# A depthwise convolution on TensorE: from four diagonal matmuls to four 32-column matmuls over shifted copies

### Which function is being tuned?

```python
u = causal_depthwise_conv(u_lru, conv_w[l], conv_b[l])
...
def causal_depthwise_conv(x, w, b):
    """x: (B, S, C); w: (CONV_WIDTH, C); b: (C,). y_t = sum_j w[j] x_{t-(W-1)+j} + b."""
    S = x.shape[1]
    xp = jnp.pad(x, ((0, 0), (CONV_WIDTH - 1, 0), (0, 0)))
    y = b
    for j in range(CONV_WIDTH):
        y = y + xp[:, j:j + S] * w[j]
    return y
...
xb = x.reshape(B, S, LRU_BLOCKS, LRU_BLOCK_WIDTH)
r = jax.nn.sigmoid((jnp.einsum('bsgi,gij->bsgj', xb, w_r).reshape(B, S, C) + b_r).astype(jnp.float32))
i = jax.nn.sigmoid((jnp.einsum('bsgi,gij->bsgj', xb, w_i).reshape(B, S, C) + b_i).astype(jnp.float32))
log_a = -LRU_C * r * jax.nn.softplus(-lam.astype(jnp.float32))
...
```

### What does the change do?

SyncE copies each tile of u by four DMA transfers into U4: a group of 32 channels becomes 128 rows, in which row 4c + s holds channel c shifted by s columns. TensorE multiplies each group by a 128x32 matrix (TW, all taps, loaded once), and the four groups write the four partition quarters of one PSUM bank. Slots of the recurrence move by one, SyncE's program in the last part becomes one loop with the copies in it, VectorE takes over the bias of the convolution in iterations 1 to 11 of the last part, and the denominators of the attention use fewer matmuls with the same columns. To make room, the weight buffers go from 6 to 5 and from 10 to 9, and the v bias from two buffers to one.

```diff
-R_U, R_C, R_G, R_X, R_Q, R_S = {}, {}, {}, {}, {}, {}
+R_U, R_4, R_C, R_G, R_X, R_Q, R_S = {}, {}, {}, {}, {}, {}, {}
 for _t in range(32):
-    _a = UNIT_AT[2] + 2 + 72 * (_t // 2) // 10 + 2 * (_t % 2)
-    R_U[_a], R_C[_a + 2], R_G[_a + 4], R_X[_a + 5] = _t, _t, _t, _t
+    _a = UNIT_AT[2] + 2 + 72 * (_t // 2) // 10 + 3 * (_t % 2)
+    R_U[_a], R_4[_a + 1], R_C[_a + 3], R_G[_a + 5], R_X[_a + 6] = _t, _t, _t, _t, _t
     if _t % 2:
-        _q = next((n for n in range(_a + 6, _a + 8) if SLOTS[n][0] == "v"), _a + 6)
-        R_Q[_q], R_S[_a + 8] = _t, _t
+        _q = next((n for n in (_a + 7, _a + 6) if n + 1 not in POINT), _a + 7)
+        R_Q[_q], R_S[_a + 9] = _t, _t
...
-            FIN_G[_at], FIN_R[_at + 1], FIN_W[_at + 1], FIN_B[_at + 2], FIN_M[_at + 4] = _f, _f, _f, _f, _f
+            FIN_G[_at], FIN_R[_at + 2], FIN_W[_at + 2], FIN_B[_at + 3], FIN_M[_at + 5] = _f, _f, _f, _f, _f
...
-NWA, NWB = 6, 10
+NWA, NWB = 5, 9
...
-        DG = sb("DG", [128, 512], BF16)[:]
+        TW = sb("TW", [128, 1024], BF16)[:]
+        U4 = sb("U4", [128, 2048], BF16)[:]
...
+            def taps(t):
+                sp.wait_ge(s_u, t + 1)
+                sp.wait_ge(s_ub, t + 1)
+                if t:
+                    sp.wait_ge(s_cv, t)
+                for g in range(4):
+                    u = Us[t % 2][32 * g:32 * g + 32, UO - 3:UO - 3 + 512]
+                    shifted = bass.AP(u.tensor, u.offset, [list(u.ap[0]), [1, 4], [1, 512]])
+                    sp.dma_start(out=U4[:, 512 * g:512 * g + 512], in_=shifted).then_inc(d_u4, 16)
...
+                if n in R_4:
+                    taps(R_4[n])
...
+            for i in range(32 + LM + 12):
+                n = NS + i
+                if i < 32:
+                    taps(32 + i)
                 if n in FIN_W:
                     write_back(FIN_W[n])
                 if n in FIN_B:
                     spread(FIN_B[n])
                 if n in FIN_G:
...
+                if i == 16:
+                    sp.wait_ge(s_fin, 16)
+                    sp.wait_ge(s_t1, N_ROPE)
+                    sp.wait_ge(s_t2, N_ROPE)
+                    sp.wait_ge(s_S, 96)
+                    for k in range(3):
+                        sp.dma_start(out=bcb[k], in_=bc_d[k]).then_inc(d_bc[k], 16)
+                    for b in range(3):
+                        load_row(b)
+                o = i - 2 - LM - 8
+                if 0 <= o < 32 and o % 2:
+                    b = o // 2
+                    store(b)
+                    if b + 3 < 15:
+                        load_row(b + 3)
+                    if b == 11:
+                        load_row(15)
...
-                for summed in range(2):
-                    for i, (tile, lo, hi, at) in enumerate(parts):
-                        for hh in range(2):
-                            lhs = (hones64 if tile < d else ones64) if summed else VT[u % 2][:, 128 * tile + 64 * hh:128 * tile + 64 * hh + 64]
-                            to = 256 * summed + at
-                            ins = pe.matmul(to_bank[64 * hh:64 * hh + 64, to:to + hi - lo], lhsT=lhs, rhs=P2[:, 512 * hh + lo:512 * hh + hi],
-                                            start=(summed == 0 and i == 0), stop=(summed == 1 and i == len(parts) - 1),
-                                            skip_group_check=True)
+                for i, (tile, lo, hi, at) in enumerate(parts):
+                    for hh in range(2):
+                        pe.matmul(to_bank[64 * hh:64 * hh + 64, at:at + hi - lo],
+                                  lhsT=VT[u % 2][:, 128 * tile + 64 * hh:128 * tile + 64 * hh + 64],
+                                  rhs=P2[:, 512 * hh + lo:512 * hh + hi], start=(i == 0), stop=False, skip_group_check=True)
+                sums = []
+                if (p0 < d) == (p1 < d):
+                    sums += [(hones64 if p0 < d else ones64, 0, 0, 2)]
+                else:
+                    sums += [(hones64 if p0 < d else ones64, 0, 0, 1), (hones64 if p1 < d else ones64, 0, 1, 2)]
+                sums += [(ones64, 1, 0, 2)]
+                for i, (lhs, w, b0, b1) in enumerate(sums):
+                    for hh in range(2):
+                        keyed = P2[:, 512 * hh:512 * hh + 512].rearrange("p (b w t) -> p w b t", w=2, t=128)[:, w, b0:b1, :]
+                        to = to_bank[64 * hh:64 * hh + 64, 256 + 128 * b0:256 + 128 * b1].rearrange("p (b t) -> p b t", t=128)
+                        ins = pe.matmul(to, lhsT=lhs, rhs=keyed, start=False, stop=(i == len(sums) - 1), skip_group_check=True)
...
-                pe.wait_ge(s_u, t + 1)
-                pe.wait_ge(s_ub, t + 1)
-                pe.wait_ge(s_dg, 4 * (t // 4 if t < 32 else t - 24) + 4)
-                for tap in range(4):
-                    ins = pe.matmul(dst[:, 0:512], lhsT=DG[:, 128 * tap:128 * tap + 128], rhs=Us[t % 2][:, UO - 3 + tap:UO - 3 + tap + 512],
-                                    start=(tap == 0), stop=(tap == 3))
+                if t == 0:
+                    pe.wait_ge(d_tw, 16)
+                pe.wait_ge(d_u4, 64 * t + 64)
+                at = 128 * channel(t)
+                for g in range(4):
+                    ins = pe.matmul(dst[32 * g:32 * g + 32, 0:512], lhsT=TW[:, at + 32 * g:at + 32 * g + 32],
+                                    rhs=U4[:, 512 * g:512 * g + 512], start=True, stop=True, skip_group_check=True)
...
-                if 1 <= i < 33:
+                if LM < i < 33:
...
-            def taps(g):
-                ch = g % 8
-                if g:
-                    dve.wait_ge(s_cv, 4 * g if g < 8 else 32 + g - 8)
-                for tap in range(4):
-                    dve.tensor_scalar(out=DG[:, 128 * tap:128 * tap + 128], in0=ident, scalar1=col(C_CW + ch * 4 + tap), scalar2=None,
-                                      op0=ALU.mult).then_inc(s_dg, 1)
+            def read_conv(t):
+                dve.wait_ge(s_cv, t + 1)
+                dve.wait_ge(s_gi, t - 1)
+                dve.wait_ge(s_ic, t - 1)
+                dve.tensor_scalar(out=Ct[t % 2], in0=bank("cv:%d" % t)[:, 0:512], scalar1=col(C_CB + channel(t)), scalar2=None,
+                                  op0=ALU.add).then_inc(s_c, 1)
...
+                if 1 <= i <= LM:
+                    read_conv(t - 1)
...
+            pool.dma_start(out=wu[1], in_=win_d[chunk(("q", 1))]).then_inc(d_q1, 16)
...
+            pool.dma_start(out=TW, in_=tw_d[:, :]).then_inc(d_tw, 16)
...
-    cw = f(conv_w)[0]
+    tw = np.zeros((32, 4, 32, 32), np.float32)
+    tw[np.arange(32), :, :, np.arange(32)] = f(conv_w)[0].reshape(4, 32, 32).transpose(2, 0, 1)
+    tw_l = f(tw.reshape(128, 1024))
```

More of the change, by code:

```diff
@@ L16 @@
 GROUP = {1: 0, 4: 1, 16: 2}
-C_BIN, C_CW, C_CB, C_BR, C_BI, C_LAM, C_FLAG, C_ONE, C_MHALF, NCST = 0, 72, 104, 112, 120, 128, 136, 137, 138, 140
-D_HBIN, D_HBR, D_HBI, D_HSC, D_SC1, D_FBU, D_TMP, D_FBK, NCST2 = 0, 36, 44, 52, 60, 68, 76, 92, 104
-B_ID, B_ONES, B_HONES, NCB = 0, 128, 192, 256
+C_BIN, C_CB, C_BR, C_BI, C_LAM, C_FLAG, C_ONE, C_MHALF, NCST = 0, 72, 80, 88, 96, 104, 105, 106, 108
+D_HBIN, D_HBR, D_HBI, D_HSC, D_SC1, D_FBU, D_FBK, NCST2 = 0, 36, 44, 52, 60, 68, 76, 88
+B_ONES, B_HONES, NCB = 0, 64, 128
 def dil(u):
@@ L87 @@
     _key = (_slot[0], _slot[1])
-    if _key not in WLAST and _key != ("v", 1):
+    if _key not in WLAST and _key not in (("v", 1), ("q", 1)):
         WORDER.append(_key)
@@ L219, in build @@
     bd_d = dt("bd", [128, 1024])
+    tw_d = dt("tw", [128, 1024])
     wap_d = dt("wap", [4, 128, 1024])
@@ L249, in build @@
         KQV = f32("KQV", 10240)
-        PPs = f32("PP", 3 * 512 + 512 + 256)
+        PPs = f32("PP", 3 * 512 + 512 + 128)
         knks = f32("knks", 1536)
@@ L265, in build @@
         sg = PPs[:, 1536:2048]
-        vb = [PPs[:, 2048 + 128 * i:2048 + 128 * i + 128] for i in range(2)]
+        vb = PPs[:, 2048:2176]
         NKN, NT1, NT2 = 3, 3, 2
@@ L273, in build @@
         wa = [bf(wA[:, 512 * i:512 * i + 512]) for i in range(NWA)]
-        wb = [wa[i] for i in (3, 4, 5, 0, 1, 2)] + [bf(tabs[:, 512 * i:512 * i + 512]) for i in range(4)]
+        wb = [wa[i] for i in (3, 4, 0, 1, 2)] + [bf(tabs[:, 512 * i:512 * i + 512]) for i in range(4)]
         wu = [AGv[:, 3, 1024 * i:1024 * i + 1024] for i in range(2)]
@@ L304, in build @@
         col2 = lambda c: cst2[:, c:c + 1]
-        ident = CB[:, B_ID:B_ID + 128]
         ones64 = CB[:, B_ONES:B_ONES + 64]
@@ L358, in build @@
         d_v1 = sem("d_v1")
+        d_q1 = sem("d_q1")
+        d_u4 = sem("d_u4")
+        d_tw = sem("d_tw")
         d_wa = [sem("d_wa%d" % i) for i in range(NWA)]
@@ L363, in build @@
         d_sin = [sem("d_sin%d" % i) for i in range(NTAB)]
-        d_vb = [sem("d_vb%d" % i) for i in range(2)]
+        d_vb = sem("d_vb")
         d_ks = [sem("d_ks%d" % i) for i in range(NKN)]
@@ L399, in build @@
         s_us = sem("s_us")
-        s_dg = sem("s_dg")
         s_cv = sem("s_cv")
@@ L484, in load_vb @@
                 at_b = 128 * (4 * GROUP[dil(u)] + u // 3)
```

(68 more changed lines are left out.)

### What did one profiled run look like?

One profiled execution on the slowest core, in us unless ns is written; L12 is line 12 of the kernel. 1 busy time (PEld: TensorE's weight loads), 2 busy tenths in 40 slices (PEclk: granted clock), 3 DMA queues, 4 the chain that ended last, 5 costly groups with the idle time before them and its releaser, 6 DMA issues.

```text
span 1166.9 us, 25258 instructions; the slowest of 8 cores (1151.1 to 1166.9 us)
## 1 busy us (share of the span) xinstructions
PE 1042.7 (89%) x7648; PEld 532.8 (46%) x7648; DVE 725.2 (62%) x1223; ACT 678.9 (58%) x892; POOL 536.7 (46%) x621
## 2 busy tenths in 40 slices
PE   4889999898997988999989986679999999999982
PEld 1455454545554444655556542224444444444430
DVE  0454476677556867657866556476567667786454
ACT  1215568587856767777534457766776666762221
POOL 5336445355343534444746543413343544555654
PEclk9999999899989998999999998889999999999997
DMA  9998452443323353324364336777964666555622
GB/s 151 205 202 159 80 114 74 91 119 105 72 88 71 87 113 112 96 73 103 101 139 153 93 69 109 129 124 140 194 109 81 113 129 120 103 131 120 138 81 106
DMA packets 88882, 134.17 MB, mean 115 GB/s; under 512 B 15024, under 2 KB 40880, under 8 KB 88752
## 3 DMA queue, kind: packets, MB, share of 16 engines
q0 software_dynamic: 36880, 60.11, 33.2%
q1 hardware_dynamic: 51872, 72.45, 20.4%
HBM read 168.76 MB, written 8.45 MB: 152 GB/s over the span
## 4 chain that ended last, share of the span: by engine, by line
PE 66%; DMA 10%; DVE 9%; issue 6%; ACT 4%; POOL 3%; SPq 1%; DVEq 1%; ACTq 0%; POOLq 0%
PE p L612 21%; PE p L742 13%; PE p L732 8%; PE p L809 5%; PE pSS L770 4%; PE p L688 3%; PE p L663 3%; DVE s_RR L1084 3%; DMA s_knks<-s_knks 3%; PE p L800 2%; DMA s_XT<-xT 2%; DMA s_ACC<-rd 2%; DVE s_RR L1078 2%; PE pSS L626 2%; DMA s_rc<-s_ACC 1%
## 5 line engine op out<-in xcount | busy, mean ns | idle before, releaser
L742 PE MATMUL p<-s_XT,s_wA 128*128 128x512 bf16 (+1 forms) x1088 | 260.1, 388 | 30.6 <-DMA s_XT<-xT 19.4
L1283 POOL TENSOR_SCALAR_AFFINE_SELECT s_PP<-s_PP 128x512 bf16<-128x512 bf16 x96 | 72.6, 757 | 281.9 <-ACT s_PP L837 281.6
L1275 POOL TENSOR_TENSOR s_t<-s_knks,s_tabs 128x512 f32<-128x512 bf16 x120 | 153.8, 1287 | 100.5 <-DMA s_knks<-s_knks 92.4
L742 PEld LDWEIGHTS p<-s_XT,s_wA 128*128 128x128 bf16 x1088 | 100.7, 100 | 168.9 <-issue 71.3
L993 DVE SCALAR_TENSOR_TENSOR s_t<-p,s_cst,s_tabs 128x512 f32<-128x512 f32 x120 | 86.7, 733 | 123.8 <-ACT s_knks L921 119.1
L921 ACT ACTIVATE s_knks<-p,s_cst 128x512 bf16<-128x512 f32 x120 | 80.4, 672 | 135.6 <-PE p L742 116.5
L612 PE MATMUL p<-s_XT,s_wA 128*128 128x512 bf16 x624 | 145.5, 387 | 0.8 <-DMA s_wA<-win 0.8
L732 PE MATMUL p<-s_wA,s_XT 128*128 128x128 bf16 x1952 | 132.5, 229 | 6.0 <-DVE s_t L993 4.6
L732 PEld LDWEIGHTS p<-s_wA,s_XT 128*128 128x128 bf16 x1952 | 123.9, 126 | 23.9 <-issue 20.0
L1004 DVE TENSOR_TENSOR s_KQV<-s_t 128x512 bf16<-128x512 f32 x120 | 102.3, 853 | 45.4 <-POOL s_t L1275 44.7
L837 ACT ACTIVATE s_PP<-pSS 128x1024 bf16<-128x1024 f32 x96 | 99.3, 1034 | 36.0 <-PE pSS L640 35.3
(11 more groups left out here) (124 smaller groups left out, 1748.0 us busy)
## 6 DMA issues: line engine op xcount, KB each, us to landing
s_tabs<-tab SPq DMA_DIRECT2D x126, 256.0 KB, 3.9
s_wA<-win POOLq DMA_DIRECT2D x117, 256.0 KB, 5.7
s_knks<-s_knks SPq DMA_DIRECT2D x232, 64.0 KB, 2.3
s_tabs<-win POOLq DMA_DIRECT2D x50, 256.0 KB, 5.2
s_XT<-xT POOLq DMA_DIRECT2D x7, 1024.0 KB, 53.6
s_ACC<-xres SPq DMA_DIRECT2D x10, 512.0 KB, 6.6
y<-s_ACC SPq DMA_DIRECT2D x10, 512.0 KB, 2.6
s_ACC<-rd SPq DMA_DIRECT2D x16, 256.0 KB
```

Source lines behind the costliest of these rows:

```text
L742: ins = pe.matmul(dst[:, 0:cols], lhsT=w[:, 128 * kc:128 * kc + 128], rhs=xcols(kc, lo, cols), start=(kc == 0), stop=(kc == 7))
L1275: pool.tensor_tensor(out=t2[i % NT2][:, 0:cols], in0=ks[i % NKN][:, 0:cols], in1=tab[e % NTAB][:, 512:512 + cols], op=ALU.mult).then_inc(s ...
```

### How long did it take before?

| what | before |
|---|---|
| median of 3 runs | 1170.5 us (1169.12 to 1284.36) |
| profiled execution, its own time | 1168.43 us |
| its span on the slowest core | 1166.9 us (cores: 1151.1 to 1166.9) |
| PE busy | 1042.7 us, 89% |
| DVE, ACT, POOL busy | 62%, 58%, 46% |
| convolution, PE L688 | 256 matmuls, 68.4 us busy |
| PE waiting for DG before L688 | 14.5 us in 4 waits |
| granted TensorE clock, mean | 0.958 on the slowest core |
| DMA share, 250 to 550 us | 0.34 to 0.36 |
| DMA share, 700 to 800 us and 800 to 850 us | 0.70 and 0.92 |

### What happened to the run time?

The edit cost 9.1% of the run time.

The changed kernel took 1278.3 us (median of 4 runs, 1274.9 to 1311.5). Its ratio to the kernel before is 1.0906, with a 95% interval of 1.0858 to 1.0953: 9% slower, where 1143 us had been forecast. The profiled execution's span is 1276.5 us on the slowest core (1256.9 to 1276.5), and the mean granted TensorE clock there fell from 0.958 to 0.913.

A forecast was written before the change was run, and what follows sets the result against it. The prediction took TensorE to bound the kernel in both stretches where most convolutions lie. From 1170.5 us it took 24 for 54 cheaper convolutions and 3 for tap-matrix waits, giving about 1143 us, range 1124 to 1165.

The forecast's parts named there:

- Four 32-column matmuls side by side cost 0.42 us in place of 0.86.: Each convolution: four matmuls overlap in about 0.22 us, plus array shape changes of about 0.1 us each; 0.44 us less.
- the overlap of the attention's 64-wide halves: Attention's weighted sums: eight 128-column matmuls start 0.25 us before the next eight, about half the 0.43 us in a row.
- 54 convolutions lie where nothing hides TensorE.: 32 convolutions in the projections and 22 in the last third, each 0.44 us less: 24 us.
- Of the 14.5 us of waits for the tap matrices 3 come back.: Ten convolutions between: TensorE's 14.5 us wait for tap matrices goes, of which 3 us are counted as gain.
- They should fit: Four 128 KB transfers per tile: estimated 4 to 6 us, given one or two slots (3.5 to 7) or about 12.
- The strongest way to the other side: Transfers queue on SyncE, land late; 64 convolutions wait 1 us each beyond the gain: about 1205 us; no separate chance.
- The chance of 0.10 for "slower": Whole kernel: chance of 0.10 for slower by over 2%, beside 0.56 for faster by over 2% and 0.34 within.

### Why was the prediction wrong?

The prediction forecast 1143 us (24 us off TensorE, 3 off a wait), and the kernel takes 1278 us, 9% more than before. **The main cause: TensorE now waits in front of most convolutions for DMA copies of u that land late, 165 us in all on the slowest core. With the same copies made but not waited for, the first die (cores 0 to 3, median) took 1176 us in place of 1265.5, with no copies at all 1156, and the kernel before 1160.** The 165 us exceed the loss of about 105 because they stand partly in place of other waits: among the projections TensorE waited on core 0 31.5 us for other engines before, and 2.0 for them and 62.1 for copies after. Step by step:

*"Four 32-column matmuls side by side cost 0.42 us in place of 0.86."* Right. From a convolution's start to the next matmul it is 0.33 us where it was 0.87. A steady iteration fell by 0.42 us, from 12.74 to 12.32, both with the copies taken out and with the narrow matmuls put alone into the kernel before; 0.44 had been forecast. That the overlap of the attention's 64-wide halves carries over to 32-wide quarters was a sound reading of the trace. The Trainium skill, "TensorE: Matmul & The Clock Gate", section "Measured speedup vs the span model", has 2.38 times for three column tiles of 512; the trace agrees in kind, 0.87 / 0.33 = 2.6 times for four.

*"54 convolutions lie where nothing hides TensorE."* Wrong for the 32 among the projections, 14 us of the sum; the 22 in the steady iterations gave their 10 us (255.6 to 245.3 with narrow matmuls alone). With narrow matmuls alone the stage among the projections took 400.0 us beside 401.2. TensorE's busy share of nine tenths (368 of 400 us on core 0) was taken for a bound. The waits were there to be read: in this stage TensorE waited on core 0 of the kernel before 31.5 us for other engines, 7.3 of them at projections and 6.7 at weighted sums for one line of VectorE. Of the 13 to 17 us taken out of TensorE 8 came back as such waits (39.4 us with narrow matmuls). Most of the rest went to the clock: TensorE's mean granted clock in the stage fell from 0.97 to 0.95, and by our estimate 2% of 359 us of busy time is 7 us. All four cores of the first die show both (medians: waits 32.0 to 41.8 us, clock 0.974 to 0.956). Which engine's order sets the stage was not tried.

*"Of the 14.5 us of waits for the tap matrices 3 come back."* Nothing came: with the copies out, iterations 1 to 11 of the last part took 97.2 us beside 97.8. The waits for the tap matrices are gone there (14.9 us on core 0), and others took their place: for one line of VectorE, 7.4 us before, TensorE waited at its projections 16.0 us.

*"They should fit": 4 to 6 us for the four copies, against one or two slots or most of an iteration of 12 us.* This is the step that failed: no wait was put down for the copies, and TensorE waited 165 us for them. It failed in three ways.

- The time to land was counted from the issue, not from the writing of u. The medians over cores 0 to 3 of the stretches, u written to first issue, first issue to end of the fourth, and from there to the convolution, are 3.4, 2.5 and 3.6 us among the projections, 0.2, 2.5 and 4.1 in iterations 1 to 10 of the last part, and 0.2, 2.6 and 6.4 in the steady iterations behind these. The first number is SyncE's program order: copies stood behind the next slot's swap. Issued a slot earlier they gave the stage back 24 of its 37 us. The second is four issues of 0.6 us one after the other: with one copy of four (0.6 us of issue, and a quarter of the bytes) TensorE's waits halved, 153.7 to 76.1 us on core 0.
- The slack was read as the duration of an iteration. TensorE's program is what counts. In iterations 1 to 10 of the last part only an attention step, a pair of gates and, from the third on, one more projection stand between a tile's projection and its convolution, and behind the convolution stands the next tile's projection. So the copy's 7 us went into a ring, u, copy, convolution, next u, of 12.3 us a turn in the mean, where a turn had taken 9.1. With the convolution moved behind the next projection and attention step the two stages of the last part gave back 13.5 and 15.8 us; it was not more in part because the copies have one buffer and had then to wait for the convolution ahead, 3.9 us after u was written in place of 0.2.
- Landing under load was left out of the sum. The 4 to 6 us were an estimate from swaps, which run among the projections, at a DMA share of 0.34 to 0.36. There it held: from the first issue to the landing of the last copy it took 5.0 us in the median. In iterations 1 to 10 of the last part it took 6.5, and in the steady ones 8.9. A single copy landed in 2.5 us at best, 3.2 in the median and 17.4 at worst, the worst beside nine weight loads at a DMA share of 0.98; the second longest wait, 13.3 us, was for copies issued right behind six loads of 512 KB in SyncE's own program. That the other loads are what delays the copies is read from the traces; no run took loads away.

The Trainium skill, "DMA: Bandwidth & Descriptors", section "Rules for kernel authors", says to issue a transfer early and wait for its semaphore late; these runs agree: issued one slot earlier, the copies gave back 24 us. The change had put a transfer between two neighbours that had met directly.

*"The strongest way to the other side: copies queue on SyncE and land late, 1 us each, 1205 us."* That was the right mechanism and too small a size: 165 us over 64 convolutions are 2.6 us each, where 1 had been put down. On top, TensorE falls to half its clock in a long wait and keeps it for a while: after a wait of 7.5 us eight matmuls took 3.54 us at a granted clock of 0.50, which take 1.73 at full clock. The chance of 0.10 for "slower" was far too small for a change that puts 256 transfers on the path of an engine with an in-order program.

What stays open: why the start is 4 to 7 us longer in all kernels with the new buffers and slots (140 to 143 us beside 136), and 5 shorter with narrow matmuls alone; and how the 20 us between the run with copies not waited for and the one without copies split into traffic and the waits that the experiment added.

### What carries over to other kernels?

Before a transfer is put between a producer and an in-order consumer, write down what stands between the two in the consumer's own program, in work and not in elapsed time, and set against it the whole way: queue position on the issuing engine, every issue, landing under load. A stage whose busiest engine shows 92% can be one where a cheaper instruction on it buys nothing; here only the stage in which the chain of waits stayed on that engine from one iteration to the next turned the saving into time. If a copy is needed, the traces speak for giving it a whole stage of the pipeline and a second buffer: with one buffer, moving its reader back moved the copy back too. No run here tried the second buffer.

### What did the runs show of the hardware?

Four matmuls with 128 rows, 32 columns of weights and 512 columns of data ran side by side in four quarters of one PSUM bank: 0.33 us from the first one's start to the next group of matmuls, beside 0.87 for four in a row. An SBUF-to-SBUF transfer of 128 KB in rows of 1 KB took 0.6 us to issue and 2.5 us at least to land. Four of them, one behind the other, had all landed 5.0 us after the first issue where other transfers took a DMA share of 0.36 (0.50 with them), and 8.9 us after it in the steady iterations, where weight loads and row loads ran beside them (0.75 with them; medians). The granted clock was 0.50 over 13 us without a matmul and 0.54 over the 4 us of matmuls after it. With 13 to 17 us less work for TensorE in a stage of 400 us, its mean granted clock there was 0.95 in place of 0.97 on core 0.
